# Splitting the last convolution chunks earlier and rearranging the ramp from the convolution module into the first FFN

### What is the reference?

```python
def conformer_conv(h, w1, b1, w_dw, b_dw, ln_g, ln_b, w2, b2):
    u = h @ w1 + b1                      # 1024 -> 2048
    a, g = jnp.split(u, 2, axis=-1)
    u = a * jax.nn.sigmoid(g)
    u = causal_depthwise_conv(u, w_dw, width=31) + b_dw
    u = jax.nn.silu(layer_norm(u, ln_g, ln_b))
    return u @ w2 + b2

def swiglu_ffn(h, w_gate, w_up, w_down):  # 1024 -> 2816 -> 1024
    return (silu(h @ w_gate) * (h @ w_up)) @ w_down

# every sub-layer: x = x + (1 + gate(c)) * sub(modulate(rms_norm(x), shift(c), scale(c)))
# layer 0: conformer_conv, FFN; layer 1: multi-scale pooling, FFN; then a last rms_norm
```

### Which lines change?

- SPLIT goes from the start of tile 3 to the start of tile 2, and `pw1` of chunks 6 and 7 does tiles 0 and 1 of both first, then tiles 2 to 4. The first parts get their own buffers (UPA).
- The first-part or whole stores of chunks 4 to 7 (POOL_V) are issued by GpSimd instead of SyncE.
- The x bias steps (`xb`, ScalarE, 40 of them) run 3 per product from product 2 on, instead of 4 per product from product 8 on. The squares of LayerNorm tiles 0 and 1 go between products 14 to 18, into the buffer of the input h (HA), and the mean of tile 0 follows product 18.
- `ramp()` is a hand-written order: statistics of tile 1, LayerNorm 0, the first four `pw2` of tile 0 at once (four PSUM banks, the contraction chunk as outer loop), the second part of chunk 6, the rest, the second part of chunk 7, `pw2` of tile 1 in the same way.
- In the ramp the LayerNorm and norm temporaries rotate over four buffers, not two. GpSimd centres tile 1 and the odd chunks of tile 0, and squares LayerNorm tiles 2 and 4 and FFN-norm tile 1. VectorE evicts the second part of chunk 7.
- w2 is loaded in three parts, earlier; the fourth w1 block in two halves. FFN piece 0 is loaded once the statistics of LayerNorm tile 1 are done; piece 1 early in the first FFN step. The tracks of the FFN steps are placed anew.

```diff
-SPLIT = TB0[3]
+SPLIT = TB0[2]
...
-    "ln": [None, (0.4, 0.84), (0.52, 0.91), (0.47, 1), (0.21, 0.8)],
-    "a3": [None, (0.41, 0.72), (0.53, 1), (0.86, 1)],
-    "f0": [(0.18, 0.2, 0.27), (0.23, 0.28, 0.84), (0.11, 0.24, 0.71), (0.51, 0.71, 0.97), (0.6, 0.65, 0.88)],
-    "pw2": [(0.09, 0.49), (0.8, 0.98), (0.19, 0.99), (0.49, 0.95), (0.58, 0.94)],
+    "ln": [None, None, None, None, (0.21, 0.8)],
+    "f0": [None, (0.07, 0.1, 0.95), (0.11, 0.24, 0.71), (0.51, 0.71, 0.97), (0.6, 0.65, 0.88)],
+    "pw2": [None, None, (0.72, 1), (0.49, 0.95), (0.58, 0.94)],
...
+POOL_SQ3 = [("a3", 2), ("a3", 4), ("f0", 1)]
...
+POOL_V = [(4, 0), (5, 0), (6, 0), (7, 0)]
...
-HELD = {1: ("w1", 3), 7: ("w2", 0), 13: ("ada", 9)}
+HELD = {1: ("w1", 3), 7: ("w2", 0), 8: ("w2", 1), 13: ("ada", 9), 16: ("w2", 2)}
...
-    base += [(oc, j) for js in (TILES[:3], TILES[3:]) for oc in (6, 7) for j in js]
+    base += [(oc, j) for js in (TILES[:2], TILES[2:]) for oc in (6, 7) for j in js]
     after = {i: [] for i in range(len(base))}
-    for c, at in enumerate(((1, 2), (3, 4), (5, 6), (8, 9), (10, 11), (13, 14), (16, 16), (18, 18))):
+    for c, at in enumerate(((1, 2), (3, 4), (5, 6), (7, 8), (9, 10), (11, 12), (14, 15), (15, 16))):
         if c in (6, 7):
-            after[at[0] - 1].append(("halo", c))
+            after[at[0]].append(("halo", c))
         for g in range(NG):
             after[at[g // 4]].append(("conv", c, g, 0))
-    for c, at in ((2, 3), (3, 5), (4, 7), (5, 10), (6, 12), (7, 15)):
+    for c, at in ((2, 3), (3, 5), (4, 7), (5, 9), (6, 11), (7, 13)):
         for q in range(4):
             after[at + q // 2].append(("cm", c, q))
     for at, t in HELD.items():
         after[at].append(t)
     for i, t in enumerate([("xb", j, c) for j in TILES for c in range(NCH)]):
-        after[8 + i // 4].append(t)
+        after[2 + i // 3].append(t)
+    for c in range(NCH):
+        for j in range(2):
+            after[14 + c // 2 if c < 6 else 11 + c].append(("sq", "a3", j, c))
+    after[18] += [("st", "a3", 0), ("mean", 0), ("vr", 0), ("rt", "a3", 0)]
     for i, (oc, j) in enumerate(base):
         out += [("bw", oc // 2)] if j == 0 and oc % 2 == 0 else []
         out += pw1(oc, j) + glu(oc, j) + ([("cm", 1, 2), ("cm", 1, 3)] if i == 0 else []) + after[i] + BLOCKS2.get(i, [])
-        if i >= 17:
-            out += sq("a3", 0)[2 * (i - 17):2 * (i - 16)]
-    out += [("conv", 6, g, 1) for g in range(NG)] + sq("a3", 0)[6:7] + sq("a3", 1)[:6] + sq("a3", 0)[7:] + lnorm(0)[:2]
-    out += [("mods", 10)]
-    return out + sq("a3", 1)[6:] + [("conv", 7, g, 1) for g in range(NG)]
-
+    return out
+
+
+def ramp():
+
+    ln0, ln1 = ([("ln", j, c) for c in range(NCH)] for j in range(2))
+    out = [("st", "a3", 1), ("mean", 1), ("wt", 0, 0)] + ln0[:1] + [("vr", 1)] + ln0[1:] + [("rt", "a3", 1)]
+    pw2 = with_squares([("pw2", 0, do) for do in range(NCH)], "f0", 0)
+    out += pw2[:8] + [("conv", 6, g, 1) for g in range(NG)] + ln1[:1] + pw2[8:10] + ln1[1:3] + pw2[10:12] + ln1[3:5] + pw2[12:] + ln1[5:]
+    out += [("conv", c, g, 1) for c in (7,) for g in range(NG)] + [("mods", 10), ("ada", 11), ("st", "f0", 0), ("rt", "f0", 0)]
+    pw2 = with_squares([("pw2", 1, do) for do in range(NCH)], "f0", 1)
+    sc = norm("f0", 0)[3:]
+    return out + sc[:5] + pw2[:7] + sc[5:] + pw2[7:]
...
-    out += [("rc", "a3", 0), ("w2", 1), ("ada", 11), ("wt", 0, 0)]
+    out = first_order() + ramp()
     before = None
-    first = [("ln", 0, c) for c in range(NCH)]
-    for k in range(NTL + 3):
+    for k in range(3, NTL + 3):
         tracks = []
-        if 2 <= k < NTL + 2:
+        if k < NTL + 2:
             at, lo, hi = PLACE["f0"][k - 2]
             tracks += [(norm("f0", k - 2)[:2], at, at), (norm("f0", k - 2)[2:], lo, hi)]
-        if k < NTL:
-            tracks.append((first if k == 0 else lnorm(k)[3:] if k < 3 else lnorm(k),) + (PLACE["ln"][k] if k else (0, 0.95)))
-        if k < 2:
-            tracks.append((lnorm(k + 1)[:2],) + PLACE["stats"][k])
-        if 1 <= k < NTL - 1:
-            tracks.append((sq("a3", k + 1),) + PLACE["a3"][k])
-        if k == 2:
-            tracks.append(([("wt", 0, 1)], 0.3, 0.3))
+        if k == 3:
+            tracks.append(([("wt", 0, 1)], 0.02, 0.02))
+            tracks.append((sq("a3", 2), 0, 0.08))
             tracks.append(([("mods", 11), ("ada", 12), ("der", 0, "gf")], PLACE["late"][0], PLACE["late"][0]))
...
+            tracks.append((lnorm(2)[:2], 0.2, 0.2))
+            tracks.append((lnorm(2)[3:], 0.24, 0.42))
+            tracks.append((sq("a3", 3), 0.42, 0.6))
+            tracks.append((lnorm(3)[:2], 0.64, 0.64))
+            tracks.append((lnorm(3)[3:], 0.7, 1))
+            tracks.append((sq("a3", 4), 0.8, 1))
+        if k == 4:
+            tracks.append((lnorm(4),) + PLACE["ln"][4])
...
+        def by_pool_cen(s):
+
+            return s[1] >= 1 or s[2] % 2 == 1
+
+        def by_dve(s):
+
+            return s[1] == NCH - 1 and s[3] == 1
...
-                return SQZ
+                return HA[:, :, NMAX:NMAX + NMAX]
             if (k, j) == ("a3", 1):
-                return SQF
+                return HA[:, :, :NMAX]
...
+        def tb_of(s):
+
+            i = TBS_I[s]
+            return (TB + SG)[i % 4] if i < RAMP_TB else TB[i % 2]
...
-                def w2(h):
-                    e.wait_ge(pe_pw1.sem, pe_pw1.at["pw1", 7 if h else 1, NTL - 1])
-                    if h == 1:
-                        e.wait_ge(d_up[(NCH - 1) % 3], up_need(NCH - 1, 1))
-                    a = NCH // 2
-                    e.dma_start(out=W2[:, a * h:a * (h + 1), :],
-                                in_=w2_d[:, a * h * D:a * (h + 1) * D].rearrange("p (k c) -> p k c", k=a)).then_inc(d_w2[h], 16)
+                    for h in range(2):
+                        if (b, h) == (3, 1):
+                            e.wait_ge(dve_u.sem, dve_u.at["pw1", 3, 1])
+                        e.dma_start(out=W1[b][h], in_=src[:, h]).then_inc(d_w1h[b][h], 16)
+
+                def w2(part):
+                    e.wait_ge(pe_pw1.sem, pe_pw1.at["pw1", (1, 3, 6)[part], NTL - 1])
+                    a, b = ((0, 4), (6, 8), (4, 6))[part]
+                    e.dma_start(out=W2[:, a:b, :],
+                                in_=w2_d[:, a * D:b * D].rearrange("p (k c) -> p k c", k=b - a)).then_inc(d_w2[part], 16)
...
+                def v_store(s):
+                    _, c, g, h = s
+                    buf, b0, lo, hi = conv_part(c, h)
+                    e.wait_ge(act_v.sem, act_v.at[s])
+                    if g == 0:
+                        e.wait_ge(d_up[c % 3], up_need(c, h))
+                    e.dma_start(out=UV[16 * g:16 * (g + 1), c, :, lo:hi], in_=buf[:, g, lo - b0:hi - b0]).then_inc(d_vp[c], 16)
...
-                    if j == 0 and do == 0:
-                        e.wait_ge(d_w2[0], 16)
-                        e.wait_ge(d_w2[1], 16)
-                    bank_free(s)
-                    for kc in range(NCH):
-                        if do == 0:
+                    if j < 2 and do == 0:
+                        for o in range(4):
+                            bank_free(("pw2", j, o))
+                        for kc in range(NCH):
+                            if j == 0 and kc in (0, 4, 6):
+                                e.wait_ge(d_w2[{0: 0, 4: 2, 6: 1}[kc]], 16)
                             e.wait_ge(act_tb.sem, act_tb.at["ln", j, kc])
-                        m = e.matmul(cols(bank_of(s), n), W2[:, kc, do * 128:(do + 1) * 128], uv("f0", j, kc),
-                                     start=kc == 0, stop=kc == NCH - 1)
-                    m.then_inc(pe_out.sem, 1)
+                            for o in range(4):
+                                m = e.matmul(cols(bank_of(("pw2", j, o)), n), W2[:, kc, o * 128:(o + 1) * 128], uv("f0", j, kc),
+                                             start=kc == 0, stop=kc == NCH - 1)
+                                if kc == NCH - 1:
+                                    m.then_inc(pe_out.sem, 1)
+                    elif j >= 2 or do >= 4:
+                        bank_free(s)
+                        for kc in range(NCH):
+                            if do == 0:
+                                e.wait_ge(act_tb.sem, act_tb.at["ln", j, kc])
+                            m = e.matmul(cols(bank_of(s), n), W2[:, kc, do * 128:(do + 1) * 128], uv("f0", j, kc),
+                                         start=kc == 0, stop=kc == NCH - 1)
+                        m.then_inc(pe_out.sem, 1)
...
```

More of the change, by code:

```diff
@@ L155 @@
     "f1": [(0.01, 0.21, 0.69), (0, 0.25, 0.71), (0.02, 0.18, 0.56), (0.29, 0.34, 0.92), (0.2, 0.5, 0.63)],
[L156 to L157 removed]
+    "late": [0.3],
 }
@@ L390, in build_nc @@
         UP = [view(UP_off + i * NG * NB * 2, [NG, NB], BF16) for i in range(3)]
-        UPB = [view(UP_off + 2 * NG * NB * 2 + i * NG * (HALO + NB - SPLIT) * 2, [NG, HALO + NB - SPLIT], BF16) for i in range(2)]
```

(112 more changed lines are left out.)

128 lines of the change are left out of this document (63 added, 65 removed).

### Where does the old version spend its time?

One profiled execution on the slowest core, in us unless ns is written; L12 is line 12 of the kernel. 1 busy time (PEld: TensorE's weight loads), 2 busy tenths in 40 slices (PEclk: granted clock), 3 DMA queues, 4 the chain that ended last, 5 costly groups with the idle time before them and its releaser, 6 DMA issues.

```text
span 1341.1 us, 23902 instructions; the slowest of 8 cores (1330.8 to 1341.1 us)
## 1 busy us (share of the span) xinstructions
PE 1262.7 (94%) x8312; PEld 718.8 (54%) x8312; DVE 701.0 (52%) x1179; ACT 539.4 (40%) x987; POOL 103.2 (8%) x143
## 2 busy tenths in 40 slices
PE   2989997789999999999999989999999999999996
PEld 1446664345555555555555655565555555555553
DVE  1356653656645544344345567676444444444766
ACT  2563587887614311111113678774111111113344
POOL 2000000022200000101001212300000000000000
PEclk9999998899999999999999999999999999999999
DMA  9967965870005009659330005315320404000222
GB/s 190 238 116 135 180 107 96 146 119 1 1 1 79 17 11 148 89 93 138 75 62 1 1 1 95 55 42 95 54 42 1 71 1 62 10 1 7 49 96 102
DMA packets 51314, 94.87 MB, mean 71 GB/s; under 512 B 20480, under 2 KB 42112, under 8 KB 43520
## 3 DMA queue, kind: packets, MB, share of 16 engines
q0 software_dynamic: 17968, 74.52, 32.4%
q1 hardware_dynamic: 33232, 18.83, 5.9%
HBM read 144.12 MB, written 8.39 MB: 114 GB/s over the span
## 4 chain that ended last, share of the span: by engine, by line
PE 78%; ACT 6%; DMA 4%; DVE 4%; issue 4%; SPq 3%; POOL 1%; DVEq 0%; ACTq 0%; POOLq 0%
PE ps L922 21%; PE ps L937 21%; PE ps L911 21%; DMA sb<-adaw 3%; PE ps L866 3%; PE ps L869 3%; PE ps L897 2%; PE ps L850 2%; SPq L612 2%; PE ps L952 1%; PE ps L883 1%; DMA sb<-sb 1%; PE ps L818 1%; SPq L621 1%; ACT sb L1035 1%
## 5 line engine op out<-in xcount | busy, mean ns | idle before, releaser
L1345 DVE SCALAR_TENSOR_TENSOR sb<-ps,sb 128x384 f32<-128x384 f32 (+2 forms) x560 | 350.3, 642 | 60.8 <-PE ps L937 26.1
L937 PE MATMUL ps<-sb 128*128 128x384 bf16 (+2 forms) x1760 | 347.3, 337 | 4.5 <-DVE sb L1339 3.6
L922 PE MATMUL ps<-sb 128*128 128x384 bf16 (+2 forms) x1760 | 346.1, 338 | 0.0
L911 PE MATMUL ps<-sb 128*128 128x384 bf16 (+2 forms) x1760 | 343.3, 336 | 0.8 <-DVE sb L1339 0.8
L1141 ACT ACTIVATE sb<-ps 128x384 f32<-128x384 f32 (+2 forms) x220 | 111.6, 508 | 573.3 <-PE ps L911 573.0
L1339 DVE TENSOR_TENSOR sb<-ps,sb 128x384 bf16<-128x384 f32 (+2 forms) x220 | 128.7, 585 | 405.6 <-PE ps L922 379.3
L937 PEld LDWEIGHTS ps<-sb 128*128 128x128 bf16 x1760 | 169.8, 97 | 137.7 <-issue 8.8
L922 PEld LDWEIGHTS ps<-sb 128*128 128x128 bf16 x1760 | 169.1, 97 | 138.2 <-issue 4.0
L911 PEld LDWEIGHTS ps<-sb 128*128 128x128 bf16 x1760 | 168.7, 96 | 135.9 <-issue 1.6
L1035 ACT ACTIVATE sb<-sb 128x384 bf16<-128x384 f32 (+6 forms) x200 | 99.5, 537 | 55.3 <-DVE sb L1345 37.8
L1090 ACT ACTIVATE sb<-sb 128x384 bf16<-128x384 f32 (+2 forms) x120 | 84.2, 723 | 29.2 <-DVE sb L1253 29.0
(11 more groups left out here) (75 smaller groups left out, 701.9 us busy)
## 6 DMA issues: line engine op xcount, KB each, us to landing
sb<-adaw POOLq DMA_DIRECT2D x24, 1024.0 KB, 10.6
sb<-wg POOLq DMA_DIRECT2D x8, 1024.0 KB, 10.3
sb<-wu POOLq DMA_DIRECT2D x8, 1024.0 KB, 16.6
sb<-wd POOLq DMA_DIRECT2D x8, 1024.0 KB, 20.9
sb<-w POOLq DMA_DIRECT2D x4, 1024.0 KB, 10.4
sb<-x POOLq DMA_DIRECT2D x2, 1792.0 KB, 46.8
y<-sb SPq DMA_DIRECT2D x2, 1792.0 KB, 5.7
sb<-sb SPq DMA_DIRECT2D x48, 65.5 KB, 6.8
```

The source lines that it names most:

```text
L911: m = e.matmul(cols(pair_banks(s)[0], n), ring[slot_of(L, p)][0][:, kc, fi * 128:(fi + 1) * 128], uv(k, j, kc), start=kc == 0, stop=kc == ...
L922: m = e.matmul(cols(pair_banks(s)[1], n), ring[slot_of(L, p)][1][:, kc, fi * 128:(fi + 1) * 128], uv(k, j, kc), start=kc == 0, stop=kc == ...
L937: m = e.matmul(bank_of(s)[:, :n], ring[slot_of(L, p)][2][:, fi, do * 128:(do + 1) * 128], z[:, fi, :n], start=fi == 0, stop=fi == nf - 1)
L1345: e.scalar_tensor_tensor(xv(k, j, c), cols(bank_of(s), n), gate, xv(k, j, c), ALU.mult, ALU.add).then_inc(dve_x.sem, 1)
```

### How fast was the old version?

| what | value |
|---|---|
| time, median of 3 runs | 1342.8 us (1342.43 to 1345.43) |
| profiled execution | 1342.85 us, span of the slowest core 1341.1 us |
| TensorE matmul busy | 1262.7 us, 94% of the span |
| VectorE / ScalarE / GpSimd busy | 701.0 / 539.4 / 103.2 us |
| mean granted TensorE clock, cores 0 to 7 | 0.98 to 0.984 |

### What was predicted before the run?

TensorE was taken to bound the kernel, starved by a serial tail between 220 and 300 us. 1342.8 - 15 (of 23 us recoverable) + 2 (denser ScalarE work before 220 us) = about 1330 us, range 1319 to 1342 us.

### Did it help?

The edit cost 0.71% of the run time.

The changed kernel took 1352.45 us (median of 5 runs, 1349.33 to 1355.02) against 1342.43 us for the kernel before. The ratio is 1.0071 with a 95% interval of 1.0048 to 1.0094: slower by 0.7%, 10 us. The forecast was 1330 us. The profiled execution took 1354.03 us, its slowest core 1352.5 us.

A forecast was written before the change was run, and what follows sets the result against it.

The forecast's parts named there:

- TensorE is starved between 220 and 300 us, about 23 us are to be had there: 220 to 300 us: TensorE idle 16.5 us, half-level clock costing some 7 us; about 15 of 23 us expected back.
- 2 us for denser ScalarE work before 220 us: Before 220 us: ScalarE, already busy 57.33 of 80 us, must take early squares beside the gates; costs 2 us.
- The wait for rearranging loads: Serial tail holding TensorE between 220 and 300 us: the convolution waits 6.7 us for its rearranging load.
- The later load of FFN piece 1 may starve the first FFN units: First FFN units: late load, with ScalarE holding up pw1's gates, eats the 13 us, about 1346 us; slower: chance 0.08.
- 24 squares to GpSimd relieve ScalarE: 220 to 300 us: 24 squares of 0.537 us, or 12.9 us, leave ScalarE, the densest helper, for GpSimd.

### Why was the prediction wrong?

**Main cause.** The change also places the convolutions of chunks 3 to 7 one to three pw1 products sooner. This stands in the diff (the list with (7, 8) where (8, 9) stood), but neither the list of the change nor the prediction prices it. Each convolution needs a load that rearranges its chunk, and these small loads share the transfer engines with 1 MB weight blocks. Chunk 3's load landed at 155.5 us before and 155.1 us after the change; its convolution was merely asked for one product sooner, so TensorE waited 3.57 us instead of 1.07 us. At chunk 7 it waited 5.26 us, where it had not waited before. The stage from chunk 3's last pw1 to the last pw1 grew by 11.8 us (100.0 to 111.8, mean of the cores), 10.5 us without moved work.

Two kernels show this. With only the sooner places of chunks 3, 4 and 5 put into the kernel before, it took 1348.57 us instead of 1342.07 us, and the stage grew by 9.0 us (100.0 to 109.0) with no work moved, by waits ahead of chunk 3 (4.06 us for 1.07) and chunk 6 (3.96 us for 1.00) and the slow matmuls behind them. With four weight transfers of that stage cut to an eighth in the changed kernel, chunk 3's load landed at 149.4 us, the stage shrank from 111.8 to 102.2 us and the kernel took 1341.91 us instead of 1352.45 us. SyncE issued chunk 3's load from 141 to 147 us in all of these kernels; how much that order costs was not measured. Next to this stage, the first FFN steps lost 10.0 us, which are explained only in part (below).

**"TensorE is starved between 220 and 300 us, about 23 us are to be had there": right, but only for that stretch.** The time from the last pw1 to the first FFN product fell from 68.7 to 53.9 us. Of this, 3.8 us are moved work (5.4 us of statistics went out, 1.6 us of convolution came in), so 11.0 us were gained where the prediction had counted 15. Idle time there fell by 4.2 us and time at the half level of 1.2 GHz by 11.1 us. What held the rest back is open. The longest wait left is 5.6 us before the four pw2 products at once, which need four free PSUM banks: VectorE's variance of tile 1 frees the last one, and beside GpSimd's centrings one operation of that chain takes 2.76 us, without them 0.63 us. But with all centrings on VectorE this wait fell to 3.46 us and the stretch still took 54.6 us.

**"2 us for denser ScalarE work before 220 us": the step that failed.** The prediction priced the stage in front of the ramp by ScalarE's load alone and put the waits for rearranging loads there at nothing. The stage had 7.1 us more idle time, and 10.6 us more at the half level, into which the clock fell behind the waits at chunk 3 and chunk 7 (the convolution behind the first took 4.46 us for 2.37). It lost 10.5 us beside the moved work. ScalarE's part was real and near the 2 us: with the weight transfers cut, 2.77 us of the wait at chunk 7 remained on every core, because ScalarE does four early squares (1.89 us) and a gate before it evicts chunk 6. In the changed kernel the late load hides it. The wait for rearranging loads stood in the waits read before, 6.7 us in all from 140 to 345 us, of which only 2.5 us lie between 220 and 300 us. The prediction counted it as something that the change removes; the change moved it ahead and made it longer.

**"The later load of FFN piece 1 may starve the first FFN units": named as the way to the other side, and the wait came, but it was no cause by itself.** TensorE did wait 3.8 us for the up weights of piece 1 on the slowest core. With the load issued ahead of GpSimd's squares that wait was gone and the kernel took 1354.85 us, no less: 1.8 us for VectorE and up to 2.1 us for ScalarE came in its place. The shorter ramp had been bought in part by putting LayerNorm of tile 2 behind it, and there it competes with LayerNorm 3 and the FFN norm of tile 1. The first FFN steps up to piece 2 took 223.3 us instead of 210.7 us, 10 us of which are not moved statistics. The prediction's sum has no term for this stretch.

**"24 squares to GpSimd relieve ScalarE": true for ScalarE, with a price on VectorE that the prediction left out.** VectorE's multiplication of LayerNorm (two SBUF operands) took 1042 ns on average where a GpSimd operation overlapped it and 573 ns where none did, over all cores and tile sizes of the changed kernel. Two of these multiplications by VectorE, then two centrings (L794) and a square (L780) by GpSimd, from 330 to 335 us:

```profile
331.58 1.14 DVE L1385 TENSOR_TENSOR sb<-sb 128x448 f32<-128x448 f32 x1
333.69 1.16 DVE L1385 TENSOR_TENSOR sb<-sb 128x448 f32<-128x448 f32 x1 [0.97 <-POOL sb L794]
```

```profile
330.07 1.39 POOL L794 TENSOR_TENSOR sb<-sb 128x448 f32<-128x448 bf16 x1
331.42 0.82 POOL L780 TENSOR_TENSOR sb<-sb 128x384 bf16<-128x384 bf16 x1
332.20 1.39 POOL L794 TENSOR_TENSOR sb<-sb 128x448 f32<-128x448 bf16 x1
```

One centring (1.39 us) and one square (0.82 us) in turn make 2.1 us per chunk, and LayerNorm 3 runs at that pace or slower there (one multiplication every 2.1 to 3.3 us). With eight of the squares back on ScalarE the wait of a gate product behind it went from 2.9 to 2.0 us and the stage that holds it, up to piece 2, from 170.0 to 168.1 us. With all centrings on VectorE the first FFN steps took 220.1 us instead of 223.3 us and the kernel 1348.24 us, so this is worth some 3 us there, and nothing in the stage that holds the main cause (112.5 us).

**The sum.** Forecast: -15 in the ramp, +2 ahead of it, 0 behind it. Measured, without moved work: -11.0, +10.5, +10.0. The three steps were off by 4, 8.5 and 10 us, which make the 22 us between 1330 and 1352.45 us. The 10.5 us ahead of the ramp are shown by two kernels: the sooner convolutions alone bring 9.0 us of loss, and the cut transfers take 9.6 us away. The 10 us behind it are explained in part: some 3 us are measured as GpSimd's share; the rest (the placing of LayerNorm 2 and 3 in one FFN step) is argued from the waits that replaced the one for the up weights, and was not undone by itself.

### What carries over to other kernels?

When a change asks for data sooner, look up when its transfer lands, not only how loaded the engines are. Where the landing time does not move, lead that is given up can turn into a wait, and into slow matmuls behind it: here at chunks 3 and 7, while the chunks between them waited at most 0.5 us. A wait that disappears in one place and returns one step later with the total unchanged (chunk 3 placed one product later: 0.47 us there, then 5.90 us at chunk 4) says that the sequence behind it sets the pace: shorten the sequence (here the shared transfers) before moving its consumers. Once the longest wait is gone, look for the one that it hid. Price a shorter stage together with its neighbours, since part of the gain may be work and waits that went there.

### What did the runs show of the hardware?

- Small SyncE transfers of 65 KB took a median of 3.9 to 5.5 us to land beside 1 MB transfers issued by GpSimd, and 2.6 to 2.7 us with four of those transfers cut to an eighth; the eight loads of one chunk were complete 5.7 us sooner (149.4 for 155.1 us). The Trainium skill, DMA: Bandwidth & Descriptors, section "Issuing engines are not separate DMA queues", says that transfers issued by different engines end up interleaved on the same 16 DMA engines. The traces agree.
- A VectorE operation with two SBUF inputs took 2.76 us beside two GpSimd centrings (1.88 us together) and 0.63 us without them, so somewhat more than the sum of both. The Trainium skill, SBUF — State Buffer, section "Who interferes with whom", says that a VectorE instruction with two SBUF inputs contends with a GpSimd instruction that reads SBUF, and calls the shared ports an exclusive lock. The trace agrees. VectorE's residual updates, which have one PSUM and one SBUF input, took 624 ns at 400 columns between 225 and 345 us, as in the kernel before (628 ns).
- The releaser that the profile names can be wrong where several semaphores are waited for: for the convolution of chunk 3 it gave VectorE's matrices (ready at 153.1 us), while the convolution started at 157.93 us, 0.3 us after its load landed.
- A wait can hide another of half its length: TensorE's wait of 5.26 us for a load became one of 2.77 us for ScalarE once the load came sooner.
